# Branch products and both output layers: three rounded products in place of fp32 products

## What was changed

`branch`, `w_o2` and `w_o3` join the split stages: twelve more weight chunks are split, and the gated attention outputs and the two merged sums get a high part from ScalarE and a low part from VectorE. The splits of the new chunks are placed among the softmax steps and the gate products. Beside that, the shift of one convolution tile is issued ahead of a weight load, one table load of ScalarE goes to the front of a norm, ScalarE makes SiLU and rounded copy of one tile after another, and in the expert stage part of the table and the clearing of buffers go from VectorE to GpSimd, with fewer register loads in VectorE's loop. The cut below leaves out the table's own operations, and GpSimd's sums, which now stay in `part` and `part3`.

```diff
-SPLIT_STAGES = ("pw1", "pw2", "ffn0_in", "ffn0_out", "w_in2a", "w_in2b0", "w_in2b", "w_in3", "ffn3_in", "ffn3_out")
+SPLIT_STAGES = ("pw1", "pw2", "ffn0_in", "ffn0_out", "w_in2a", "w_in2b0", "w_in2b", "branch", "w_o2", "w_in3", "w_o3", "ffn3_in", "ffn3_out")
...
+        def gated_parts(j):
+
+            kind, i, hh = jobs[j]
+            z, at = (ZA, 0) if kind == "nsa" else (ZB, 4)
+            q = slice(i * P, (i + 1) * P)
+            whole = sq256[:, at + 2 * hh:at + 2 * hh + 2, q]
+            return whole, proj_r[:, z + 2 * hh:z + 2 * hh + 2, q], sq_r[:, at + 2 * hh:at + 2 * hh + 2, q]
...
             turns_pre = C_MOE // RING
             for c in range(RING, 3 * RING):
+                if c - RING == KD - 2:
+                    shift(KD - 2)
                 sp.wait_ge(pre_begun, c - RING + 2)
                 sp.dma_start(slot(c), w_stream[c]).then_inc(dense_landed[c % RING], 16)
-                if c - RING < KD - 1:
+                if c - RING < KD - 2:
                     shift(c - RING)
                 if c - RING == KD - 2:
                     shift(KD - 1)
...
+                z = ZB if br else ZA
                 for k in range(4):
-                    w, first = block_of(BOFF["branch"] + 4 * n + k)
+                    w_high, w_low, first = parts_of(BOFF["branch"] + 4 * n + k)
                     for half in range(2):
-                        mm = pe.matmul(ps[:, 2 * (j % 2) + 4 * br + half, 0:SEQ], w[:, half * P:half * P + P],
-                                       sq256[:, 4 * br + k, :], start=(k == 0), stop=(k == 3))
+                        o, cols = ps[:, 2 * (j % 2) + 4 * br + half, 0:SEQ], slice(half * P, half * P + P)
+                        mm = pe.matmul(o, w_high[:, cols], proj_r[:, z + k, :], start=(k == 0), stop=False)
                         begun(half == 0 and first, mm)
+                        pe.matmul(o, w_high[:, cols], sq_r[:, 4 * br + k, 0:SEQ], start=False, stop=False)
+                        mm = pe.matmul(o, w_low[:, cols], proj_r[:, z + k, :], start=False, stop=(k == 3))
                 if br:
                     mm.then_inc(S["br_done"], 1)
...
                     pe.wait_ge(S["in2_dve"], PAIRS2)
-                    pe.wait_ge(S["y_ready"], 4)
+                    pe.wait_ge(S["input_low"], 8 * 4 + 4)
                     branch(0)
...
             pe.wait_ge(S["br_ready"], 6)
             for j in range(4):
                 b = 2 * (j % 3)
-                pair(BOFF["w_o2"] + j * KD, KD, lambda k: hn256[:, k, :], SEQ, b, S["wo2_done"],
-                     (lambda k: pe.wait_ge(S["br_ready"], k + 1)) if j == 0 else None)
+                split_pair(BOFF["w_o2"] + j * KD, KD, hn_r, in_low, SEQ, b, S["wo2_done"],
+                           after_split(5) if j == 0 else None)
...
-                pair(BOFF["w_o3"] + j * KD, KD, lambda k: hn256[:, k, :], SEQ, b, S["wo3_done"],
-                     (lambda k: pe.wait_ge(S["merged"], k + 1)) if j == 0 else None)
+                split_pair(BOFF["w_o3"] + j * KD, KD, hn_r, merged_low, SEQ, b, S["wo3_done"],
+                           after_split(7) if j == 0 else None)
                 bank_owner[b] = (S["x3_ready"], 2 * j + 1)
                 bank_owner[b + 1] = (S["x3_ready"], 2 * j + 2)
...
                         split_weights(first_block // CH + k - 4)
-                    if k == KD - 2 and i:
+                    if i and k == (0 if i == 1 else KD - 2):
                         act.activation(warm, eps_col, ACT.Sqrt)
                     ready(k)
...
-            for k in range(KD + 1):
-                if k < KD:
-                    act.wait_ge(S["normed"], normed_at(1, k))
-                    act.activation(sq[:, k, :], conv_y[:, k, :], ACT.Silu, bias=vcol("ln_b", k))\
-                       .then_inc(S["ln_silu"], 1)
-                if k:
-                    act.wait_ge(S["ln_silu"], k)
-                    act.activation(hn_r[:, k - 1, :], sq[:, k - 1, :], ACT.Copy)\
-                       .then_inc(S["input_high"], 1)
+            for k in range(KD):
+                act.wait_ge(S["normed"], normed_at(1, k))
+                act.activation(sq[:, k, :], conv_y[:, k, :], ACT.Silu, bias=vcol("ln_b", k)).then_inc(S["ln_silu"], 1)
+                act.wait_ge(S["ln_silu"], k + 1)
+                act.activation(hn_r[:, k, :], sq[:, k, :], ACT.Copy).then_inc(S["input_high"], 1)
             for j in range(5):
...
+                act.wait_ge(S["slots_low_taken"], 6)
...
+            def gated_high(j):
+
+                act.wait_ge(S["y_ready"], j + 1)
+                whole, high_part, _ = gated_parts(j)
+                act.activation(high_part, whole, ACT.Copy).then_inc(S["input_high"], 1)
+
             exps(0)
             exps(1)
             for s in range(len(subs)):
                 copies(s)
                 if s + 2 < len(subs):
                     exps(s + 2)
+                if s and subs[s - 1][0] != subs[s][0]:
+                    gated_high(subs[s - 1][0])
                 split_weights(chunk2(merge_pairs_done(s) - 1 + LOOK))
+                if s >= len(subs) - 2:
+                    split_weights(BOFF["branch"] // CH + s - len(subs) + 2)
+            gated_high(len(jobs) - 1)
             for p in merge_order:
                 act.wait_ge(S["in2_dve"], p + 1)
                 dst, _ = tiles2(p)
                 act.activation(dst, dst, ACT.Sigmoid).then_inc(S["in2_act"], 1)
-
+            split_weights(BOFF["branch"] // CH + 3)
             for m in range(KD):
+                act.wait_ge(S["br_ready"], m + 1)
+                act.activation(hn_r[:, m, 0:SEQ], part[:, m % 2, 0, :], ACT.Copy).then_inc(S["input_high"], 1)
+                if m in (1, 3, 5):
+                    split_weights(BOFF["w_o2"] // CH + m // 2)
+
+            for m in range(KD):
+                if m == 2:
+                    split_weights(BOFF["w_o2"] // CH + 3)
                 if m in (4, 6):
-                    split_weights(BOFF["w_in3"] // CH + m - 4)
+                    split_weights(BOFF["w_in3"] // CH + m // 2 - 1)
                 if m == KD - 2:
                     act.activation(warm, eps_col, ACT.Sqrt)
                 act.wait_ge(S["wo2_done"], m + 1)
...
+            split_weights(BOFF["w_o3"] // CH + 2)
+            for m in range(KD):
+                act.wait_ge(S["merged"], m + 1)
+                act.activation(hn_r[:, m, 0:SEQ], part3[:, m % 2, 0, :], ACT.Copy).then_inc(S["input_high"], 1)
+                if m == 1:
+                    split_weights(BOFF["w_o3"] // CH + 3)
...
             step(dve.tensor_copy(unpick[:, :, P:P + NE], token_w))
             dve.tensor_tensor(unpick[:, :, P + NE:P + 2 * NE], token_w, unpick[:, :, P:P + NE].bitcast(F32), ALU.subtract)
-            dve.memset(w_col[0:CAP, :], 0.0)
-            dve.memset(select[0:CAP, :].bitcast(F32), 0.0).then_inc(S["rows_ready"], 1)
-            dve.wait_ge(S["slots_low_taken"], 6)
-            dve.memset(ps[0:CAP, 6:8, :], 0.0).then_inc(S["moe_down"], 1)
+            dve.tensor_copy(pick_item, pick[:, :, 0:CAP]).then_inc(S["pick_item"], 1)
             dve.wait_ge(S["table_ready"], 1)
             items = dve.value_load(table[0:1, 16:17], min_val=NE, max_val=MAX_ITEMS)
...
             with dve.Fori(0, items) as i:
-                owner_of = dve.value_load(table[0:1, bass.ds(i, 1)], min_val=0, max_val=NE - 1)
-                start_of = dve.value_load(table[0:1, bass.ds(i + 17, 1)], min_val=0, max_val=SLOTS - 1)
                 start = dve.value_load(table[0:1, bass.ds(i + 18, 1)], min_val=0, max_val=SLOTS - 1)
...
-                    if kind == "down" and u == 4:
-                        dve.tensor_copy(pick_item, from_pick(start_of)).then_inc(S["pick_item"], 1)
                     if kind == "down" and u == 7:
                         dve.wait_ge(S["unpicked"], i + 1)
                         dve.tensor_copy(select[0:CAP, :].rearrange("p (t c) -> p t c", t=2), unpicked[:, :, 0:P])
-                        dve.tensor_reduce(w_found[0:CAP, :], found_weight(owner_of), AX.XY, ALU.add)\
-                           .then_inc(S["w_found"], 1)
+                        dve.tensor_tensor(found[0:CAP], unpicked[:, :, P:].rearrange("p t (j e) -> p t j e", j=2),
+                                          valid_of(i), ALU.mult).then_inc(S["w_found"], 1)
                         dve.wait_ge(S["w_found"], i + 1)
-                        dve.tensor_tensor(w_col[0:CAP, :], w_found[0:CAP, :], valid[0:CAP, bass.ds(i, 1)], ALU.mult)\
+                        dve.tensor_reduce(w_col[0:CAP, :], found[0:CAP], AX.XYZ, ALU.add)\
                            .then_inc(S["rows_ready"], 1)
             for half in range(2):
...
                                   proj[:, z + 2 * hh:z + 2 * hh + 2, q], ALU.mult).then_inc(S["y_ready"], 1)
+            def gated_low(j):
+
+                whole, high_part, low = gated_parts(j)
+                low_part(low, whole, high_part, "input_low")
...
+                    gated_low(subs[s - 1][0])
```

(74 more changed lines are left out.)

## The program it belongs to

```python
# block 1: convolution layer, SwiGLU, pooling layer, mixture of 8 experts
u = jax.nn.silu(layer_norm(u, ln_g, ln_b)); u = u @ w_pw2 + b_pw2
y = y + combine[..., e:e + 1] * swiglu(h, e_gate[e], e_up[e], e_down[e])   # each expert e, top 2 of 8
# block 2: two attentions (y_a, y_b: 512 wide) after one input projection
y_a = o_a * silu(z_a); y_b = o_b * silu(z_b)
m = sigmoid(gate_a) * (y_a @ w_a) + sigmoid(gate_b) * (y_b @ w_b)         # branch
x = x + rms_norm_2(m @ w_o, norm_post)                                    # w_o2
# block 3: LRU, mLSTM and stick-breaking outputs, then SwiGLU
merged = sigmoid(g_a) * ya + sigmoid(g_b) * yb + sigmoid(g_c) * yc        # ya, yb, yc: products outs3
x = x + merged @ w_o                                                      # w_o3
```

## The kernel as it stood

| Measure | Value |
| --- | --- |
| Median of three runs | 2035.29 us |
| The profiled execution's own time | 2033.0 us |
| Its span | 2031.3 us |
| TensorE (PE) busy | 1982.9 us, 98% |
| VectorE (DVE) busy | 1498.1 us, 74% |
| ScalarE (ACT) busy | 1186.6 us, 58% |
| GpSimd (POOL) busy | 56.1 us, 3% |
| Granted TensorE clock, mean | 0.996 |
| ScalarE, high part of one dense chunk (L1375) | 1908 ns |
| VectorE, low part of one dense chunk (L1780) | 2293 ns |
| TensorE busy from 470 to 1330 us (experts) | 859.26 of 860 us |
| TensorE busy from 1500 to 1553 us (end of attention) | 50.57 of 53 us |
| VectorE busy in the same stretch | 38.99 of 53 us |

### One profiled run, no edit

How to read it: one execution, slowest core, us unless ns; L and a number is a source line. 1 busy time by engine, 2 the same in 40 slices (tenths; PEclk the granted TensorE clock), 3 DMA queues, 4 the chain that set the end, 5 groups by cost and what they waited for, 6 DMA issues and landing times.

```text
span 2031.3 us, 31711 instructions
## 1 busy us (share of the span) xinstructions
PE 1982.9 (98%) x12238; PEld 1735.9 (85%) x12238; DVE 1498.1 (74%) x1630; ACT 1186.6 (58%) x1264; POOL 56.1 (3%) x99
## 2 busy tenths in 40 slices
PE   8999999999999999999999999999989999999997
PEld 7789998688888888888888888889978879989997
DVE  7765654889999999899899999977485358546652
ACT  4164443777777777777778777763354356325442
POOL 3020000000000000000000000010000000020000
PEclk9999999999999999999999999999999999999999
DMA  6634553399999999999999999974523334444551
GB/s 253 170 122 170 180 194 125 136 359 374 357 372 367 365 371 353 372 362 367 363 363 376 358 372 363 366 268 167 187 83 106 126 111 157 167 145 187 187 182 47
DMA packets 75863, 510.23 MB, mean 251 GB/s; under 512 B 8320, under 2 KB 14464, under 8 KB 14592
## 3 DMA queue, kind: packets, MB, share of 16 engines
q1 hardware_dynamic: 75776, 508.98, 67.2%
HBM read 506.66 MB, written 2.29 MB: 251 GB/s over the span
## 4 chain that ended last, share of the span: by engine, by line
PE 85%; DVE 6%; ACT 4%; issue 3%; DMA 1%; POOL 0%; SPq 0%; DVEq 0%; ACTq 0%; POOLq 0%
PE ps L900 9%; PE ps L904 9%; PE ps L903 9%; PE ps L634 9%; PE ps L637 8%; PE ps L638 8%; PE ps L925 4%; PE ps L929 4%; PE ps L928 4%; PE ps L611 3%; PE ps L1191 2%; PE ps L1194 2%; PE ps L1193 2%; PE ps L1126 1%; PE ps L911 1%
## 5 line engine op out<-in xcount | busy, mean ns | idle before, releaser
L1895 DVE TENSOR_TENSOR ring_r<-ring,high 128x2048 fp32r<-128x2048 f32 x227 | 518.0, 2290 | 53.7 <-ACT high L1565 29.8
L1565 ACT ACTIVATE high<-ring 128x2048 fp32r<-128x2048 f32 x224 | 428.6, 1914 | 16.9 <-DMA ring<-w_stream 16.4
L1780 DVE TENSOR_TENSOR ring_r<-ring,high 128x2048 fp32r<-128x2048 f32 x120 | 274.8, 2293 | 127.5 <-ACT high L1375 127.3
L903 PE MATMUL ps<-ring_r,big_r 128*128 128x512 f32 x896 | 349.1, 390 | 0.0
L637 PE MATMUL ps<-scr_r,high 128*128 128x256 f32 (+1 forms) x1200 | 343.0, 286 | 0.0
L1375 ACT ACTIVATE high<-ring 128x2048 fp32r<-128x2048 f32 x120 | 228.2, 1908 | 163.8 <-PE ps L634 93.8
L1895 DVE TENSOR_TENSOR ring_r<-ring,scr_r 128x2048 fp32r<-128x2048 f32 x112 | 256.5, 2290 | 36.4 <-ACT scr_r L1565 35.1
L634 PE MATMUL ps<-sq_r,high 128*128 128x272 f32 (+1 forms) x832 | 238.4, 286 | 5.4 <-DVE scr_r L1787 5.4
L638 PE MATMUL ps<-sq_r,ring_r 128*128 128x272 f32 (+1 forms) x832 | 237.8, 286 | 0.0
L637 PEld LDWEIGHTS ps<-scr_r,high 128*128 128x128 f32 x1200 | 227.5, 190 | 0.3
L1565 ACT ACTIVATE scr_r<-ring 128x2048 fp32r<-128x2048 f32 x112 | 214.5, 1915 | 17.6 <-DMA ring<-w_stream 17.4
(11 more groups left out here) (483 smaller groups left out, 3771.9 us busy)
## 6 DMA issues: line engine op xcount, KB each, us to landing
ring<-w_stream SPq DMA_DIRECT2D x477, 1024.0 KB, 4.8
big<-spread SPq DMA_DIRECT2D x32, 146.0 KB, 3.1
spread<-big SPq DMA_DIRECT2D x8, 151.0 KB, 5.1
h<-h_in SPq DMA_DIRECT2D x1, 1088.0 KB, 5.0
out<-hn SPq DMA_DIRECT2D x1, 1024.0 KB, 4.7
vec<-vec_in SPq DMA_DIRECT2D x1, 576.0 KB, 7.9
```

The costliest lines, as they stand in the source:

```text
L903: pe.matmul(o, x_item_high[:, k, :], w_low[:, cols], start=False, stop=False)
L1565: act.activation(w_high, w, ACT.Copy).then_inc(S["moe_high"], 1)
L1780: dve.tensor_tensor(w_low, blocks_at(c, 0, CH), w_high.bitcast(F32), ALU.subtract).then_inc(S["weights_low"], 1)
L1895: dve.tensor_tensor(w_low, w, w_high.bitcast(F32), ALU.subtract).then_inc(S["moe_low"], 1)
```

## Timing with the edit

The kernel now needs 0.91% more time.

The changed kernel takes 2054.72 us (2054.09 to 2058.88) against 2035.37 us, a ratio of 1.0091 with a 95% interval of 1.0068 to 1.0114: slower by 19 us. The profiled execution spans 2052.4 us, 21.1 us more than before.

| Stage | Before, us | After, us | Difference |
| --- | --- | --- | --- |
| start to first attention score | 1462.9 | 1462.0 | -0.9 |
| first score to last branch product | 123.0 | 145.9 | +22.9 |
| w_o2 and its norm, to the third input projection | 37.2 | 32.2 | -5.0 |
| third input projection | 155.5 | 155.5 | 0.0 |
| outs3 | 20.6 | 27.8 | +7.2 |

The account below looks back on a forecast made before the run. TensorE, busy for 98% of the span, was taken as the bound. Gains of 14 to 15 us less 10 to 13 lost left about 3, side changes about 4: likeliest 2028 us, range 2016 to 2037.

Parts of the forecast that it names:

- The cheaper products: In branch, w_o2 and w_o3, 192 products each get 0.07 to 0.08 us cheaper: 14 to 15 us of TensorE work.
- The sum of what is lost: New waits in the attention and before w_o3 lose 10 to 13 us, so the three groups bring only about 3 us.
- the softmax steps: In the attention, VectorE's low part precedes the next softmax scaling: 1 to 2 us lost on each of four or five steps.
- the two splits of weight chunks ahead of branch products: VectorE splits before the first branch product and before the second chunk's products: 2 to 3 us lost on each.
- the products ahead of the third output layer: Before w_o3, VectorE has a split beside three gate products for every two tiles: 1 to 2 us lost.
- The side changes: Outside the three groups, the table load, earlier shift and VectorE's lighter start into the experts together save about 4 us.
- the table load: A side change: ScalarE's table load of 1.28 us leaves the path.
- an earlier shift: A side change: issuing a shift earlier can save up to 4.3 us of DMA waits.
- The strongest way to slower: Softmax chain waits 3 us or more at seven job changes; with two splits about 26 us against 19 gained; 2042 us.

## Afterwards

### Why the prediction was wrong

The prediction expected 2028 us, within 2016 to 2037; the changed kernel took 2054.72.

- **The main cause of the slowdown.** Work that the branch conversion put into VectorE's and ScalarE's queues stands ahead of work that TensorE waits for. From the first score to the last branch product the time rose from 123.0 to 145.9 us; with the branch products alone back in fp32 it was 123.0 us and the kernel took 2033.74 us. With all the work kept and VectorE's low parts moved behind the softmax scaling, the stretch was 135.2 us and the kernel 2045.10 us; with the first three branch chunks split earlier as well, 129.6 us and 2038.72 us. So order accounts for 16.3 of the 22.9 us. The other 6.6 us stay open, and no order tried made the branch conversion pay.
- **The cheaper products: right.** The prediction took 0.07 to 0.08 us off each of 192 products, 14 to 15 us. The stage of the second block's output layer, where nothing new waits, fell from 37.2 to 32.2 us, 5.0 us for 64 products. The Trainium skill, FP8 and Floating Point Precision, section TensorE Precision Notes, counts true FP32 as four passes through the array; three for four would give 0.324 us, an estimate from that page and the 0.432 us of an fp32 product. The trace shows 0.36 us, so the measured gain is smaller than that rule's.
- **The sum of what is lost: this step failed.** The prediction put 10 to 13 us on all new waits (its terms as stated add up to 9 to 18). The measured loss, with an estimated 5 us gain of each group added back, is 27.9 us in the attention and branch and 9.1 us around the third output layer, 37 us in all. By its terms: the softmax steps, put at 4 to 10 us, cost 8.7 (the waits for scaled probabilities went from 5.3 to 14.0 us); the two splits of weight chunks ahead of branch products, 4 to 6 us, cost 6.9; the products ahead of the third output layer, 1 to 2 us, cost 7.2. A wait of 3.0 us for PSUM banks not yet freed and the lower clock after the waits, about 11 us, were put at nothing. So it saw the waits of the attention in kind and nearly in size; it left out what follows a wait, and missed the chain ahead of the third output layer.
- **Why a short operation blocks.** ScalarE made the high part behind four exponentials, VectorE waited for it with the low part, and the scaling that TensorE needs came behind the low part. The Trainium skill, TensorE: Matmul & The Clock Gate, section Architectural detail, calls the queues of ScalarE and VectorE strict FIFO; the trace agrees, with VectorE idle 1.52 us ahead of a low part while a scaling whose exponentials were long done stood behind it.
- **The clock: left out.** After some of the waits the granted clock fell to its 1.2 GHz level, and a product took 0.64 us and not 0.36. About 11 us of the attention's loss are such products, by an estimate (busy time up 6.0 us, 5 us of cheaper work). With the waits filled with throwaway products the clock was 0.98 in place of 0.89 and the stretch 6.0 us shorter, in the one execution that was profiled; the timed ratio of that kernel, 1.0077 (1.0047 to 1.0108), could not be told from the changed kernel's 1.0091. So a cost of the clock on the path is shown for about 6 us of one execution, and the 11 us are not shown in full.
- **The products ahead of the third output layer: 1 to 2 us forecast, 7.2 measured.** The prediction counted one split of 2.3 us beside the gate products. It missed that ScalarE's rounding stands behind a chunk that lands late (4.21 us), and that the whole chain passes this on to TensorE (3.34 us); 2.5 of the 7.2 us are products at a lower clock. With that layer alone back in fp32 the stage took its old 20.6 us and the kernel 2051.97 us, a timed difference inside the noise; by the stages this conversion was a net loss of 4.1 us (7.2 lost, 3.1 won).
- **The side changes: 4 us forecast, 0.9 in this trace.** From the convolution's last sum to the first expert product the time fell from 278.2 to 276.6 us, about the table load's 1.28 us, and from there to the first score from 1080.3 to 1079.0 us. But the convolution ended 2.0 us later, where an earlier shift was to save up to 4.3 us: the last tile's transfer took 6.85 us and not 3.10. Over seven profiled kernels with the earlier shift the convolution's last sum started between 101.3 and 108.0 us (104.4 before), so that move has no steady effect here. What sets that landing was not tried.
- **The strongest way to slower had the right place and the wrong size.** It named waits of 3 us or more at each of seven job changes, 21 us, and 2042 us, and got a chance of 0.14. The waits for scaled probabilities grew by 8.7 us, with six waits of at most 3.3 us. That the time came out slower owes as much to the clock and the third output layer, which this way did not hold; it was still 13 us short.

### What to carry to other kernels

An operation that is short is not cheap when it waits: before putting a new one into an in-order queue, ask what its operand waits for and what stands behind it. Price a new wait of TensorE by its length and by the products after it that may run at half the clock (here 0.64 us in place of 0.36). Convert a stage where its inputs and splits have slack (here the second output layer, 5 us won), and check the stage ahead of it, which is where the third one lost 7.2 us.

### What the runs showed of the hardware that I had not expected

After some waits of 2 to 4 us the granted clock fell, after others it did not. After a wait of 3.26 us TensorE ran at 0.50 for a full 5 us stretch of dense products; after one of 2.92 us (ended at 1508.64 us) the granted clock stayed at 1.00:

```profile
1508.64 0.66 PE L1103 MATMUL ps<-ident,scr 128*128 128x128 f32 x4 [2.92 <-DVE scr L2253]
```

```profile
1505.00:1510.00 5.00, 2.08 (x19) 1.00 0.02 3
1510.00:1515.00 5.00, 5.00 (x43) 1.00 0.00 0
```

The kernel before has such a drop too: 0.66 from 1480 to 1485 us, after a wait of 2.17 us.

```profile
1480.00:1485.00 5.00, 4.29 (x25) 0.66 0.00 0
```

Executions of one kernel differ in this as well. Of eleven further executions of the kernel before, the quickest spanned 2029.7 us at a mean granted clock of 0.995 and the longest 2044.2 us at 0.990. A difference of a few us between two single executions is therefore read from a stage that repeats (from the first score to the last branch product, 123.0 us in all three profiled kernels with fp32 branch products), not from the whole span.
